# Another order of the weight slots for the second rows of the gate projection

### Which function is being tuned?

```python
    h = h + FFN_RES_WEIGHT * rmsnorm(f, g[5])
    gate = jax.nn.sigmoid(rmsnorm(h, g[6]) @ ple_w_gate[i])
    e = p[i] @ ple_w_proj[i]
    h = h + rmsnorm(gate * e, g[7])
```

### What was edited?

The eight slots of the second rows are taken in the order 0, 1, 2, 4, 6, 3, 5, 7, in both gate phases. The first column half (slots 0, 2, 4, 6) then ends behind the fifth of the eight. Slots are freed in the same new order. The sigmoid, product and gain row of that half stand earlier in the queues of ScalarE and VectorE: behind the third weight split for the next phase, ahead of the fourth and of the split of the turned first rows (`x_part`). Its square stands behind `x_part` and ahead of the second half's sigmoid. Operations and their sizes stay the same.

```diff
--- before.py
+++ after.py
@@ -137,6 +137,7 @@
         self.act_reads = 4 * RH if name == "ret_in" else act * self.groups
 
         self.window = 0 if kind == "in" else 8 if name.startswith("ple") else 4 if n == 8 else 6
+        self.second = [0, 1, 2, 4, 6, 3, 5, 7] if name.startswith("ple_gate") else list(range(self.slots))
 
 
 def make_plan():
@@ -145,7 +146,7 @@
     for row in phase_list():
         p = Phase(*row)
         p.slot0, p.group0, p.act0, p.dve0 = slot, group, act, dve
-        for s in range(p.slots):
+        for s in p.second:
             if p.kind == "in" and s % p.per_block == p.per_block - 1:
                 release[slot + s] = ("sums", group + 2 * (s // p.per_block) + 2)
             elif p.kind == "out" and s >= p.slots - 2:
@@ -692,9 +693,9 @@
                         hooks[s]()
                 for s in range(ws, ph.slots):
                     part(s, 0)
-                for s in range(ws, ph.slots):
-
-                    if s == ph.slots - TURN_AHEAD and b is not None:
+                for at, s in enumerate(ph.second[ws:], ws):
+
+                    if at == ph.slots - TURN_AHEAD and b is not None:
                         turn_h(b, 0)
                     part(s, 1)
 
@@ -1396,24 +1397,36 @@
                               scaled=False)
                 split_to(ph.slot0 + 8)
 
-                def read(t):
-                    if t == 0:
-                        act.preload_act_table_set("sigmoid_and_others")
+                def gates(t, halves):
                     act.wait_ge(r_in_made, 2 * b + t + 1)
-                    for n in range(2):
+                    for n in halves:
                         g = 2 * t + n
                         act.wait_ge(sums_done, gate.group0 + g + 1)
                         act.activation(work[:, EW_S + g * 512:EW_S + (g + 1) * 512],
                                        sums[(gate.group0 + g) % BANKS][:, :], ACT.Sigmoid,
                                        scale=r_in[:, t:t + 1]).then_inc(act_read, 1)
-                    for n in range(2):
+
+                def gated_squares(t, halves):
+                    for n in halves:
                         g = 2 * t + n
                         act.wait_ge(gated, 4 * layer + g + 1)
                         squared(gated_sq, 4 * layer + g + 1)
                         act.activation(junk[:, 0:COLS], work[:, EW_S + g * 512:EW_S + (g + 1) * 512], ACT.Square,
                                        scale=D ** -0.5, accum_out=f_sq[:, g:g + 1]).then_inc(gated_sq, 1)
 
-                out_phase(f"ple_gate{layer}", b + 1, [], read)
+                base = gate.slot0
+                split_to(base + RING)
+                act.preload_act_table_set("sigmoid_and_others")
+                gates(0, (0, 1))
+                gated_squares(0, (0, 1))
+                split_to(base + gate.slots + 3)
+                gates(1, (0,))
+                split_to(base + gate.slots + 4)
+                x_part(b + 1, 0)
+                gated_squares(1, (0,))
+                gates(1, (1,))
+                gated_squares(1, (1,))
+                h_squares(b + 1, 0)
 
             ffn(1, 2)
             ple(0, 3)
@@ -1990,22 +2003,33 @@
                 x_part(b, 1, lambda: split_to(ph.slot0 + 7))
                 split_to(ph.slot0 + 8)
 
-                def first(t):
-
-                    for n in range(2):
+                def gate_rows(t, halves):
+
+                    for n in halves:
                         g = 2 * t + n
                         s = work[:, EW_S + g * 512:EW_S + (g + 1) * 512]
                         dve.wait_ge(act_read, PHASES[name].act0 + g + 1)
                         dve.tensor_tensor(s, s, work[:, EW_E + g * 512:EW_E + (g + 1) * 512], ALU.mult).then_inc(gated, 1)
                     dve.wait_ge(post_loaded, 16 * (post_order.index(name) + 1))
-                    for n in range(2):
+                    for n in halves:
                         g = 2 * t + n
                         dve.wait_ge(gated, 4 * layer + g + 1)
                         dve.tensor_tensor(fg[:, t, n, :], work[:, EW_S + g * 512:EW_S + (g + 1) * 512],
                                           post_gain[:, n * COLS:(n + 1) * COLS], ALU.mult).then_inc(fg_made, 1)
 
-                out_phase(name, b + 1, [], first,
-                          lambda t: add_normed(name, b + 1, t, lambda: dve.wait_ge(fg_made, 4 * layer + 2 * t + 2)))
+                def new_rows(t):
+                    add_normed(name, b + 1, t, lambda: dve.wait_ge(fg_made, 4 * layer + 2 * t + 2))
+
+                gate = PHASES[name]
+                split_to(gate.slot0 + RING)
+                gate_rows(0, (0, 1))
+                new_rows(0)
+                split_to(gate.slot0 + gate.slots + 3)
+                gate_rows(1, (0,))
+                split_to(gate.slot0 + gate.slots + 4)
+                x_part(b + 1, 0)
+                gate_rows(1, (1,))
+                new_rows(1)
 
             ffn(1, 2)
             ple(0, 3)
```

### What did one profiled run look like?

The page is one execution under the profiler, slowest core; times in us unless marked ns, Lnnn a source line. Parts: engine busy times, 40 slices in busy tenths (PEclk is TensorE's granted clock), DMA queues, the critical chain, the costliest instruction groups (busy, mean ns, idle before and its releaser), DMA issues.

```text
span 1368.3 us, 19738 instructions
## 1 busy us (share of the span) xinstructions
PE 1363.4 (100%) x6983; PEld 1159.0 (85%) x6983; DVE 953.5 (70%) x1128; ACT 718.8 (53%) x976; POOL 134.5 (10%) x162
## 2 busy tenths in 40 slices
PE   9999999999999999999999999999999999999999
PEld 8888888888888888888888888888888888888887
DVE  6777768888667776587777464677775676577675
ACT  6444455444354444475445366654444565545674
POOL 0111010000011110120110011111110110002100
PEclk9999999999999999999999999999999999999999
DMA  8656637555646666447667454455567456555431
GB/s 272 200 184 200 209 129 257 188 174 183 202 137 194 191 217 221 149 148 233 189 200 231 156 181 159 144 165 184 184 216 237 153 166 205 182 176 171 164 127 63
DMA packets 186822, 251.18 MB, mean 184 GB/s; under 512 B 15323, under 2 KB 115715, under 8 KB 186755
## 3 DMA queue, kind: packets, MB, share of 16 engines
q1 hardware_dynamic: 186460, 250.17, 56.8%
q10 hardware_dynamic: 295, 0.13, 0.0%
HBM read 249.19 MB, written 1.05 MB: 183 GB/s over the span
## 4 chain that ended last, share of the span: by engine, by line
PE 96%; DVE 2%; ACT 1%; POOL 0%; issue 0%; DVEq 0%; ACTq 0%; POOLq 0%
PE sums L536 15%; PE sums L538 15%; PE sums L537 15%; PE sums L715 13%; PE turn L715 11%; PE sums L721 7%; PE turn L721 6%; PE turn L536 2%; PE turn L538 2%; PE turn L537 2%; PE turn L645 1%; DVE w_lo L1654 1%; PE turn L553 0%; PE turn L559 0%; PE turn L550 0%; PE turn L1027 0%
## 5 line engine op out<-in xcount | busy, mean ns | idle before, releaser
L1654 DVE TENSOR_TENSOR w_lo<-raw,w_hi 128x1024 fp32r<-128x1024 f32 x460 | 556.0, 1243 | 151.3 <-ACT w_hi L1190 148.9
L1190 ACT ACTIVATE w_hi<-raw 128x1024 fp32r<-128x1024 f32 x460 | 473.4, 1055 | 281.5 <-DMA raw<-in_ffn_w_up_dram 85.5
L536 PE MATMUL sums<-w_hi,y_hi 128*128 128x512 f32 x510 | 200.5, 393 | 0.0
L538 PE MATMUL sums<-w_hi,y_lo 128*128 128x512 f32 x510 | 198.7, 390 | 0.0
L537 PE MATMUL sums<-w_lo,y_hi 128*128 128x512 f32 x510 | 198.5, 389 | 0.0
L715 PE MATMUL sums<-x_both,w_hi 128*128 128x512 f32 x768 | 183.6, 391 | 0.4 <-DVE w_lo L1654 0.4
L715 PEld LDWEIGHTS sums<-x_both,w_hi 128*128 128x128 f32 x768 | 141.3, 188 | 28.1 <-DVE w_lo L1654 0.6
L536 PE MATMUL sums<-w_hi,x_both 128*128 128x512 f32 x392 | 155.4, 396 | 0.0
L538 PE MATMUL sums<-w_hi,x_both 128*128 128x512 f32 x392 | 152.9, 390 | 0.0
L715 PE MATMUL turn<-x_both,w_hi 128*128 128x512 f32 x640 | 152.7, 391 | 0.0
L537 PE MATMUL sums<-w_lo,x_both 128*128 128x512 f32 x392 | 152.6, 389 | 0.0
(11 more groups left out here) (243 smaller groups left out, 1551.4 us busy)
## 6 DMA issues: line engine op xcount, KB each, us to landing
raw<-in_ffn_w_gate_dram SPq DMA_DIRECT2D x176, 256.0 KB, 3.7
raw<-in_ffn_w_up_dram SPq DMA_DIRECT2D x176, 256.0 KB, 4.4
raw<-in_ffn_w_down_dram SPq DMA_DIRECT2D x176, 256.0 KB, 3.6
raw<-in_ret_w_in_dram SPq DMA_DIRECT2D x96, 256.0 KB, 3.9
raw<-in_conv_w_in_dram SPq DMA_DIRECT2D x64, 256.0 KB, 3.7
raw<-in_attn_w_in_dram SPq DMA_DIRECT2D x64, 256.0 KB, 4.0
raw<-in_sb_w_in_dram SPq DMA_DIRECT2D x48, 256.0 KB, 3.5
raw<-in_ret_w_out_dram SPq DMA_DIRECT2D x32, 256.0 KB, 3.6
```

The lines of the kernel that those rows point to most:

```text
L536: pe.matmul(bank[:, :], a, wh, start=(first and c == 0), stop=False, skip_group_check=True)
L538: mm = pe.matmul(bank[:, :], b, wh, start=False, stop=(last and c == SC - 1), skip_group_check=True)
L1190: act.activation(w_hi[:, n % RING].rearrange("p c n -> p (c n)"), raw[:, n % RAW].rearrange("p c n -> p (c n)"), ACT.Copy).then_inc(hi_mad ...
L1654: dve.tensor_tensor(w_lo[:, n % RING].rearrange("p c n -> p (c n)"), raw[:, n % RAW].rearrange("p c n -> p (c n)"), w_hi[:, n % RING].rear ...
```

### What were the times without the change?

| | value |
|---|---|
| time, median of 3 | 1370.72 us |
| span of the profiled execution | 1368.3 us |
| TensorE matmuls busy | 1363.4 us (100%) |
| TensorE weight loads busy | 1159.0 us (85%) |
| VectorE busy | 953.5 us (70%) |
| ScalarE busy | 718.8 us (53%) |
| GpSimd busy | 134.5 us (10%) |
| TensorE idle for the new `h` (L645, waiting for DVE L1721) | 0.8 us in 2 waits |

### Did it help?

Run time stayed within half a per cent, up by 0.18%.

The changed kernel took 1372.81 us (median of 20 runs, 1372.15 to 1373.35) against 1370.45 us for the kernel before in the same rounds (20 runs, 1369.70 to 1371.02). The ratio is 1.0018, with a 95% interval of 1.0012 to 1.0024: slower by 2.36 us. The span of the profiled execution is 1370.9 us against 1368.3 us.

The account below looks back on a forecast made before the run. The prediction took TensorE to bound the kernel, with only holds at the two gate boundaries counting. Later high parts and a later new `h` gave about +1.2 us per gate, +2.4 us in all: 1373.1 us, range 1371.3 to 1374.6.

Parts of the forecast that it names:

- The path it named: Each gate: added VectorE operations delay scaling and high parts, then last sigmoid, add on `h` and transposes; about +1.2 us.
- TensorE bounds the kernel, so only its waits at the gates count: Whole kernel: TensorE is busy in nearly all of the span, so only what holds it at two gate boundaries counts.
- VectorE has no room for the early half: Gate end: four weight subtractions take 4.62 us, scaling starts right behind at 600.91; two added operations take about 1.28 us.
- The two operations are what holds the scaling up: VectorE at gate end: two added operations precede the scaling, moving ScalarE's high parts from 601.62 to about 602.95.
- A new wait for high parts of about 0.5 us at the next phase: Next phase's start: high parts ready at about 603.6, TensorE wants them at 603.07.
- The last sigmoid behind the square delays the new `h` by the square's length: ScalarE at gate end: last sigmoid follows high parts and square (0.63 plus 0.19 us), running from about 604.7 to 605.4.
- both terms: Gate end: late high parts and the square ahead of the last sigmoid; add on `h` near 608.05 instead of 606.91.
- The gain that would have been: Both gates: second-row transposes wait about 0.55 us for new `h`; removable at most about 1.1 us, giving 1369.6 us.

### Why was the prediction right?

The prediction said 1373.1 us, 2.4 us slower, with a range of 1371.3 to 1374.6; measured were 1372.81 us, 2.36 us slower. The path it named is the one that the traces show. One cause on that path it did not see, and that the number holds all the same is luck in part.

The main cause of the 2.36 us: behind each of the two gates TensorE gets the new rows of `h` later, by 1.16 us at the first (this and every such delay here is counted from the start of the first rows' transposes in the same trace, which comes just ahead of what the change delays). Three parts make up the 1.16 us. The scaling of the turned first rows starts 1.39 us later on VectorE. The stretch from there to the add on `h` is 0.81 us shorter, because one half of the gate is done ahead of it. And 0.58 us of that is given back, because ScalarE's last sigmoid stands behind the first half's square. With the two delays removed (slot 3 in its old place, gate operations behind the scaling, both squares behind the last sigmoid), and the early product's gain with them, the kernel took 1370.48 us, against 1370.53 us for the kernel before beside it.

- **TensorE bounds the kernel, so only its waits at the gates count.** Right. TensorE did the same 6983 matmuls, and its added idle time is that of the gates: 0.56 us for high parts at the first start of each next phase, and 1.5 us instead of 0.8 for the new `h`, over both gates. The transposes of the new second rows came 1.16 us later at the first gate and 1.17 us at the second, 2.33 of the 2.36 us. The recorded idle times add up to less, 0.56 + 0.74 - 0.40 = 0.90 us at the first gate. Most of the rest is time that the record hides: matmuls start 0.23 us apart but are shown with 0.39 us, so the record of the one before covers 0.16 us of a new wait (0.73 us in the start of the phase, 0.56 us in the record). Another 0.07 us is that the two matmuls right behind this wait took 0.53 us instead of 0.46.

- **VectorE has no room for the early half.** Right in its numbers. The prediction took 1.3 us for the product and the gain row and a scaling delayed by so much. They took 601.26 - 599.86 = 1.40 us, and the scaling moved by 1.39 us. In front of the scaling VectorE works without a pause from the first weight subtraction at 596.46.

- **The two operations are what holds the scaling up.** They are enough for it, but not its only cause, and the other one is what the prediction did not see. The same order of slots also uses slot 3 two places later, so the fourth weight slot of the next phase comes late: its high part started at 599.81 instead of 597.00. With the new order alone, and no gate operation moved, VectorE sat idle for 0.96 us before that slot, the scaling was 1.05 us late, and the kernel took 1372.44 us, 1.91 us more than the kernel before. With slot 3 in its old place and the operations ahead of the scaling it took 1372.81 us. Each is enough by itself to slow the kernel. Together they do not add up, since the operations run in the gap that the late slot leaves: 1.39 us of delay together, 1.05 and 1.41 us alone. The prediction never weighed the late slot, and its sum comes out because that delay hides behind the other. A forecast for the order alone by its reasoning would have been "no change", and wrong.

- **A new wait for high parts of about 0.5 us at the next phase.** Measured 0.56 us by the record, and 0.73 us in the start of the phase. The high parts came 1.40 us later, and the other 0.67 us were slack.

- **The last sigmoid behind the square delays the new `h` by the square's length.** Right. With that sigmoid moved ahead of the square, and the scaling as late as in the changed kernel, the kernel took 1371.65 us; its add on `h` and the transposes came 0.57 us earlier at the first gate. So this place in ScalarE's queue is worth about 1.2 of the 2.4 us. That the order alone costs about as much without any square in front (1.9 us) has another reason: nothing is done early there, so the whole 1.05 us by which its scaling is late reaches `h`, while in the changed kernel the early half takes 0.81 us off. The prediction's sum holds both terms: it puts the add 1.14 us later, and measured are 1.16 us.

- **The gain that would have been.** The prediction put it at 1.1 us at most. With only the early sigmoid kept nothing was gained, 1370.48 us: the add on `h` started 7.45 us behind the start of the first rows' transposes, and 7.44 us in the kernel before. The sigmoid alone shortens no chain, since both products can start only behind the scaling's split on VectorE, and both squares behind them. The product ahead of the scaling does shorten the chain, by 0.81 us, but it holds the scaling up by 1.4 us. VectorE has no idle time there (in the kernel before it works without a pause from 596.37 on), and each of the three runs that put the product there was slower, the best by 1.12 us. Whether any other place for product and square would pay was not tried.

The Trainium skill says in "Trainium Architecture — The Big Picture", section "Inside one NeuronCore", that each engine has its own instruction stream and that they "synchronize only through semaphores". This case's trace agrees: with the new order alone VectorE sat idle for 0.96 us and began the fourth subtraction at 601.51, when ScalarE's high part had ended at 600.42 + 1.06 = 601.48. That a stream keeps its order shows there too: ScalarE sat idle for 3.02 us until TensorE had used slot 3, and for about the last 1.4 us of that the sum of the first half was ready (in the changed kernel its sigmoid started 1.11 us ahead of the first rows' transposes), but its sigmoid stood further back in the queue and started at 604.51.

### What carries over to other kernels?

Taking an operation off the end of a chain helps only if doing it earlier holds up nothing that matters more. Here it took 0.81 us off the end of the chain and put 1.4 us on its start, since the engine that had to do it was never idle there. Look at what that engine starts next, and who waits for it. Reordering the use of buffers also reorders their release: ask for each buffer that is used later who refills it, and in front of what in that engine's queue. When two changes of one edit each delay the same operation, undoing one alone may recover nothing (1372.81 us with and without the late slot), so test each alone and both undone.

### What did the runs show of the hardware that was not expected?

On VectorE an operation of 512 columns that follows an unrelated one starts 0.60 us behind it (two took 1.28 or 1.29 us in a row of the timeline, 0.69 us one). The gain row that reads the product just made started 600.65 - 599.86 = 0.79 us behind it. So splitting two products and two gain rows into product, gain row, product, gain row costs 0.19 us for each dependent pair: the two operations in front of the scaling took 0.79 + 0.61 = 1.40 us, where two unrelated ones would take about 1.20.

The Trainium skill says in "VectorE: DVE Perf Modes", section "The DRAIN you can't avoid", that the next operation does not start until the pipeline is empty, that one which is not held starts earlier, and, from a row of copies, that "the semaphore costs nothing extra here". The trace agrees with the second: unrelated operations overlap by 0.09 us. The third does not carry over to this case, where an operation that waits for the result of its neighbour starts 0.11 us after that one's recorded end, 0.19 us later than an unrelated one. How much of the 0.19 us is the semaphore and how much the result itself no run here separates.
